# Two layers with product-key experts: only the first tile's queries and routing in front of the experts, the samples last in layer 0

**Trace summary.** How to read it: one execution, slowest core, us unless ns; L and a number is a source line. 1 busy time by engine, 2 the same in 40 slices (tenths; PEclk the granted TensorE clock), 3 DMA queues, 4 the chain that set the end, 5 groups by cost and what they waited for, 6 DMA issues and landing times.

```text
span 2487.2 us, 20142 instructions
## 1 busy us (share of the span) xinstructions
PE 1911.7 (77%) x6151; PEld 935.5 (38%) x6151; DVE 1470.0 (59%) x3338; ACT 560.0 (23%) x1759; POOL 725.6 (29%) x612
## 2 busy tenths in 40 slices
PE   8968289889678777966788768687878578878666
PEld 3456255569333222322333223233322246523221
DVE  0053632128587777377648953765793665556965
ACT  0000222000223223124213321332221122212222
POOL 4000000000445454233334442333442222224442
PEclk9985556699899999988899989788989787789988
DMA  8200100434899999989999999889999799799997
GB/s 288 92 14 1 38 1 0 131 107 136 355 421 421 422 420 399 420 346 408 412 422 421 390 418 367 328 338 408 404 384 404 275 353 346 301 368 388 386 377 301
DMA packets 160437, 759.29 MB, mean 305 GB/s; under 512 B 22205, under 2 KB 63049, under 8 KB 80329
## 3 DMA queue, kind: packets, MB, share of 16 engines
q0 software_dynamic: 84480, 608.21, 60.4%
q1 hardware_dynamic: 75848, 149.80, 16.7%
HBM read 752.35 MB, written 5.60 MB: 305 GB/s over the span
## 4 chain that ended last, share of the span: by engine, by line
DMA 26%; PE 21%; DVE 15%; issue 5%; ACT 2%; SPq 1%; PEldq 1%; POOL 1%; PEld 0%; DVEq 0%; ACTq 0%; POOLq 0%
DMA uv<-in_experts_dram,slots 19%; PE ps L1879 11%; DVE uv L1787 5%; PE ps L502 4%; PE ps L824 2%; DMA last_w<-in_odd_w_in_dram 2%; DMA sample_cache<-in_odd_w_in_dram 2%; PE ps L796 1%; PE ps L657 1%; PEldq L1915 1%; SPq L1494 1%; POOL uv L1769 1%; ACT diag L1855 1%; DVE acc L1801 1%; DMA out_dil_p_dram<-dil_val 1%
## 5 line engine op out<-in xcount | busy, mean ns | idle before, releaser
L1769 POOL DMA_INDIRECT uv<-in_experts_dram,slots x576 | 695.0, 1207 | 1700.3 <-PE ps L1879 1017.0
L1879 PE MATMUL ps<-uv,diag 128*128 128x512 f32 (+1 forms) x1880 | 975.2, 660 | 274.6 <-ACT diag L1855 213.9
L1787 DVE CUSTOM_DVE_ANT_0 uv<-uv,x 128x1024 f32<-128x1024 f32 x512 | 623.0, 1225 | 308.2 <-DMA uv<-in_experts_dram,slots 248.3
L1879 PEld LDWEIGHTS ps<-uv,diag 128*128 128x128 f32 (+1 forms) x1880 | 349.4, 198 | 816.4 <-issue 462.6
L1833 ACT ACTIVATE gelu<-dot 128x2 f32<-128x2 f32 x288 | 58.6, 203 | 1046.1 <-DVE dot L1787 1045.8
L1855 ACT ACTIVATE diag<-const,wgt 128x128 f32<-128x128 f32 (+1 forms) x470 | 165.0, 387 | 9.4
L1842 ACT ACTIVATE wgt<-gate,gelu 128x1 f32<-128x1 f32 x576 | 137.9, 286 | 55.3 <-SPq L1982 17.6
L1801 DVE SCALAR_TENSOR_TENSOR acc<-uv,wgt,acc 128x1024 f32<-128x1024 f32 x101 | 129.4, 1281 | 0.8 <-ACT wgt L1842 0.8
L1787 DVE CUSTOM_DVE_ANT_0 uv<-uv,xs 128x1024 f32<-128x1024 f32 x64 | 78.0, 1224 | 75.7 <-DMA uv<-in_experts_dram,slots 74.4
L425 PE MATMUL ps<-even_w,xT 128*128 128x512 f32 (+3 forms) x240 | 96.9, 559 | 1.0 <-DMA even_w<-in_even_w_in_dram 1.0
L563 PE MATMUL ps<-xT,uv 128*128 128x128 f32 (+1 forms) x768 | 86.2, 275 | 1.6 <-DMA uv<-in_peer_w_q_dram 1.6
(11 more groups left out here) (409 smaller groups left out, 1935.9 us busy)
## 6 DMA issues: line engine op xcount, KB each, us to landing
uv<-in_peer_w_q_dram SPq DMA_DIRECT2D x16, 1024.0 KB, 12.3
sample_cache<-in_cache_dil_kv_dram SPq DMA_DIRECT2D x64, 256.0 KB, 7.7
first_w<-in_odd_w_in_dram SPq DMA_DIRECT2D x12, 1024.0 KB, 11.3
last_w<-in_odd_w_in_dram SPq DMA_DIRECT2D x12, 1024.0 KB, 12.9
sample_cache<-in_odd_w_in_dram SPq DMA_DIRECT2D x12, 1024.0 KB, 15.7
uv<-in_experts_dram,slots POOLq DMA_INDIRECT x576, 11.4
even_w<-in_even_w_in_dram SPq DMA_DIRECT2D x8, 1024.0 KB, 8.6
first_w<-in_peer_w_q_dram SPq DMA_DIRECT2D x8, 1024.0 KB, 9.6
```

Of the source, the lines that this page charges most:

```text
L1769: self.k.nc.gpsimd.indirect_dma_start(out=self.uv[:, s % RING, :], out_offset=None, in_=self.table, in_offset=bass.IndirectOffsetOnAxis(ap ...
L1787: ins = nc.vector.tensor_tensor_reduce(self.uv[:, s % RING, 0:D], self.uv[:, s % RING, 0:D], x, 1.0, 0.0, ALU.mult, ALU.add, self.dot[:, g ...
L1879: last = nc.tensor.matmul(k.bank(c)[0:m, :], self.diag[:, s % RING, 0:m], self.uv[:, s % RING, D + 512 * c:D + 512 * (c + 1)], start=(j == ...
```

**Old kernel.**

- median of three runs: 2486.18 us (2484.42 to 2536.17)
- the profiled execution: 2488.96 us, span 2487.2 us
- busy: TensorE, VectorE, GpSimd, ScalarE: 1911.7, 1470.0, 725.6, 560.0 us
- moved by DMA: 759.29 MB, mean 305 GB/s; the gathers' queue 608.21 MB
- chain that ended last: DMA 26%, TensorE 21%, VectorE 15%
- granted TensorE clock, whole run: 0.864

**Task.**

```python
def peer_ffn(x, w_q, sub_keys, u, v):
    q = (xt @ w_q).reshape(n, PEER_HEADS, 2, PEER_QDIM // 2)
    s = jnp.einsum('nhcd,hckd->nhck', q, sub_keys)
    s1, i1 = lax.top_k(s[:, :, 0], PEER_TOPK)
    s2, i2 = lax.top_k(s[:, :, 1], PEER_TOPK)
    ...
    top, sel = lax.top_k(cand, PEER_TOPK)
    eidx = jnp.take_along_axis(cidx, sel, axis=-1)
    gate = jax.nn.softmax(top, axis=-1)
    ...
    a = gelu(einsum('nhkd,nd->nhk', u[ek], xk))
    return einsum('nhk,nhkd->nd', gk * a, v[ek])

# in each layer
y = layer_norm(ALPHA * y + mixer(y), ln_mix_g, ln_mix_b)
y = layer_norm(ALPHA * y + peer_ffn(y, ...), ln_ffn_g, ln_ffn_b)
```

**Change tried.** The output weights of layer 0 are loaded during the sparse attention, to a place of their own. In front of the experts, the projection with norm covers prompt tiles 0 and 1 only. One block then runs, on each engine in program order, the sub-keys' transposes, this projection, tile 0's transposes, queries and routing, and tile 1's transposes and queries. Queries now come out by rows and are transposed behind it, and the query weights stay in the gathers' ring (8 MB, loaded once for both tiles). Tile 1's routing and the samples' projection, norm, queries and routing become side work of layer 0's first 134 steps, the samples with a load of the query weights of their own. Layer 0 visits tile 0, tile 1, samples, and the windows of layer 1's mixers start earlier.

```diff
+def wait_all(eng, done):
+
+    for sem, n in done:
+        eng.wait_ge(sem, n)
+
+
-def alone(k, *stages, scalar=None, following=()):
+def alone(k, *stages, scalar=None, following=(), loads=None):
 ...
             for part in ("early loads", "sync"):
-                for stage in stages:
+                for stage in loads or stages:
 ...
-def transpose_x(k, name, tiles=(0, 1, 2), banks=ALL_BANKS):
+def transpose_x(k, name, tiles=(0, 1, 2), banks=ALL_BANKS, after=(), by=("vector", "scalar")):
 ...
-def project_wide(k, name, w, groups, out, wbuf, t, banks):
+def project_wide(k, name, w, groups, out, wbuf, t, banks, after=(), by=("vector", "scalar"), resident=False):
-    @stage.on("early loads")
-    def _(sp):
-        for i in range(slots):
-            load(sp, i)
-
-    @stage.on("sync")
-    def _(sp):
-        for i in range(slots, len(pieces)):
-            sp.wait_ge(piece_done, i - slots + 1)
-            load(sp, i)
+    if not resident:
+        @stage.on("early loads")
+        def _(sp):
+            for i in range(slots):
+                load(sp, i)
+
+        @stage.on("sync")
+        def _(sp):
+            for i in range(slots, len(pieces)):
+                sp.wait_ge(piece_done, i - slots + 1)
+                load(sp, i)
 
     @stage.on("tensor")
     def _(pe):
+        wait_all(pe, after)
 ...
-                if i != begun:
+                if i != begun and not resident:
 ...
-def project_out_and_norm(k, name, catT, w_piece, gain, bias, w, gb, z, stats, tiles=(0, 1, 2), banks=ALL_BANKS, before_loads=()):
+def project_out_and_norm(k, name, catT, w_piece, gain, bias, w, gb, z, stats, tiles=(0, 1, 2), banks=ALL_BANKS, before_loads=(),
+                         in_place=False):
 ...
         for i in range(slots):
-            load(sp, i)
+            if not in_place:
+                load(sp, i)
 ...
-            if n == 0:
+            if n == 0 and not in_place:
 ...
             norm_third(k, z[0:r, :], k.x[0:r, t, :], gb[0:r, 0, :], gb[0:r, 1, :])
+            nc.vector.memset(k.pad[:, :], 0.0).then_inc(normed, 1)
 ...
-        alone(k, attention(k, "nsa", items, attention_buffers(k, "nsa", 1024, 512, outer)))
+        bufs = (qs[:, :, :, :].rearrange("p n t d -> p (n t d)").rearrange("p (i w) -> p i w", w=1024),
+                k.sbuf("nsa_probT", [128, 2, 512], ctx=outer), k.sbuf("nsa_small", [128, 4, 3, 4], ctx=outer))
+        alone(k, attention(k, "nsa", items, bufs), load_w_out)
 ...
-VISITS = ((0, 0), (0, 2), (0, 1), (1, 0), (1, 1), (1, 2))
+VISITS = ((0, 0), (0, 1), (0, 2), (1, 0), (1, 1), (1, 2))
 STEPS = [SLOTS // 4 if t == 2 else SLOTS for _, t in VISITS]
 FIRST = [sum(STEPS[:i]) for i in range(len(STEPS) + 1)]
 
 ...
 WINDOWS = (
-    ("route 0 2", FIRST[0], ()),
-    ("route 0 1", FIRST[0] + 60, ()),
+    ("layer 0", FIRST[0], ()),
     ("mixer 0", FIRST[1] + 6, (3,)),
     ("route 1 0", FIRST[3] - 50, ()),
-    ("nothing", FIRST[3] - 10, (3,)),
-    ("mixer 1", FIRST[3] + 6, (3,)),
-    ("route 1 1", FIRST[4] - 44, ()),
-    ("mixer 2", FIRST[4] - 8, (1, 3)),
+    ("mixer 1", FIRST[3] - 10, (3,)),
+    ("route 1 1", FIRST[4] - 54, ()),
+    ("mixer 2", FIRST[4] - 16, (1, 3)),
     ("route 1 2", FIRST[5] - 46, ()),
     ("nothing", FIRST[5] - 10, (3,)),
 )
 ...
 def build(nc, a, o):
 ...
+        w_out = a["even_w_out"][0]
+
+        def even_piece(i, dst):
+
+            if i < 2:
+                return [(dst, w_out[256 * i:256 * (i + 1)].rearrange("(c p) n -> p c n", p=128))]
+            return [(dst[64 * kv:64 * kv + 64], w_out[512 + 256 * kv + 128 * (i - 2):512 + 256 * kv + 128 * (i - 1)]
+                     .rearrange("(g d) n -> d g n", d=HD)) for kv in range(KV)]
+
+        w = nc.alloc_sbuf_tensor_at("even_w_out", [128, KC // 2, 2, D], F32, offset=W_OUT_AT)
+        load_w_out, w_out_in = Stage(k, 0), k.sem("w_out_in")
+
+        @load_w_out.on("sync")
+        def _(sp):
+            pieces = [move for i in range(KC // 2) for move in even_piece(i, w[:, i])]
+            for dst, src in pieces:
+                sp.dma_start(dst, src).then_inc(w_out_in, 16)
+            sp.wait_ge(w_out_in, 16 * len(pieces))
+
+        first_mixer(k, a, o, load_w_out)
         k.fresh_semaphores()
         with ExitStack() as ctx:
             slots = k.sbuf("slots", [128, TILES, SLOTS], U32, ctx)
             gate = k.sbuf("gate", [128, TILES, SLOTS], ctx=ctx)
             xs = k.sbuf("xs", [128, D], ctx=ctx)
             experts = Experts(k, a["experts"], slots, gate, xs, a["ln_ffn_g"], a["ln_ffn_b"], (o["y_prompt"], o["y_sample"]), ctx)
-            r = lambda layer, t, qT, keysT, inner, routed=experts.routed, own=None: route(
-                k, f"route{layer}{t}", layer, t, qT, keysT, slots[:, t], gate[:, t], xs, inner, 0 if routed is None else 2, routed,
-                own)
-            w_out = a["even_w_out"][0]
-
-            def even_piece(i, dst):
-
-                if i < 2:
-                    return [(dst, w_out[256 * i:256 * (i + 1)].rearrange("(c p) n -> p c n", p=128))]
-                return [(dst[64 * kv:64 * kv + 64], w_out[512 + 256 * kv + 128 * (i - 2):512 + 256 * kv + 128 * (i - 1)]
-                         .rearrange("(g d) n -> d g n", d=HD)) for kv in range(KV)]
+            r = lambda layer, t, qT, keysT, inner, routed=experts.routed, own=None, bank0=2, after=(): route(
+                k, f"route{layer}{t}", layer, t, qT, keysT, slots[:, t], gate[:, t], xs, inner, bank0, routed, own, after)
+            work = {"nothing": []}
+            w_q, gain, bias = a["peer_w_q"][0], a["ln_mix_g"][0], a["ln_mix_b"][0]
+
+            def turn_queries(name, rows, qT, r, banks, **how):
+
+                groups = [([rows[0:r, 128 * (i + j):128 * (i + j + 1)] for j in range(4)], qT[:, i:i + 4, :]) for i in range(0, 2 * PH, 4)]
+                return transposes(k, name, groups, banks, **how)
 
             with ExitStack() as first:
-                qT = k.sbuf("peer_qT", [128, 2 * PH, NTOK], ctx=first)
                 keysT = k.sbuf("peer_keysT", [128, 2 * PH, NK], ctx=first)
-                wbuf = experts.uv[:, :, :].rearrange("p s (c n) -> p s c n", n=256)
+                qT_last = k.sbuf("peer_qT1", [128, 2 * PH, 128], ctx=first)
                 with ExitStack() as load:
-                    keys = k.sbuf("peer_keys", [128, 2 * PH, 128], ctx=load)
+                    qT = (k.sbuf("peer_qT0", [128, 2 * PH, 128], ctx=load), qT_last)
+                    rows = k.sbuf("peer_q", [128, 2 * PH * 128], ctx=load)
+                    keys = rows[:, :].rearrange("p (a b) -> p a b", b=128)
+                    out = project_out_and_norm(k, "even_out", k.xT, even_piece, gain, bias, w, experts.gb, experts.z, experts.stats,
+                                               (0, 1), (0, 1, 2, 3), in_place=True)
                     turn = turn_keys(k, "peer_keys", a["peer_sub_keys"][0], keys, keysT, (6, 7))
-                    queries = project_cols(k, "peer_q0", a["peer_w_q"][0], 2 * PH * 128, qT, wbuf, (cols(0),), (0, 1, 2, 3, 4, 5))
-                    with ExitStack() as mix:
-                        w = k.sbuf("even_w_out", [128, 4, 2, D], ctx=mix)
-                        gb, z, stats = experts.gb, experts.z, experts.stats
-                        alone(k, project_out_and_norm(k, "even_out", k.xT, even_piece, a["ln_mix_g"][0], a["ln_mix_b"][0], w, gb, z, stats),
-                              following=(turn, queries))
-                    alone(k, transpose_x(k, "x1"))
-                    alone(k, turn, queries)
-                with ExitStack() as load:
-
-                    first_route, rest = r(0, 0, qT, keysT, load, None), project_cols(
-                        k, "peer_q12", a["peer_w_q"][0], 2 * PH * 128, qT, wbuf, (SMP, cols(1)), (4, 5, 6, 7), ("scalar",))
-                    alone(k, first_route, rest, scalar=(rest, first_route))
+                    chain = []
+                    for t in range(2):
+                        by = ("vector", "scalar") if t == 0 else ("scalar",)
+                        x1 = transpose_x(k, f"x1_{t}", (t,), (4, 5) if t == 0 else (2, 3), out.tile_done[t], ("scalar",))
+                        q = project_wide(k, f"peer_q{t}", w_q, ((0, 2 * PH * 128),), lambda j: rows[:, 512 * j:512 * (j + 1)],
+                                         experts.uv, t, (0, 1, 4, 5) if t == 0 else (0, 1, 2, 3),
+                                         x1.done + turn.done + out.tile_done[t], by, t == 1)
+                        chain += [x1, q, turn_queries(f"peer_qT{t}", rows, qT[t], 128, (6, 7) if t == 0 else (0, 1),
+                                                      after=q.done + turn.done, by=by)]
+                    first_route = r(0, 0, qT[0], keysT, load, None, slice(0, 128), 4, chain[2].done)
+                    alone(k, turn, out, *chain[:3], first_route, *chain[3:], scalar=(turn, out, *chain, first_route),
+                          loads=(turn, chain[1], out))
                 k.side = True
-                work = {"nothing": []}
```

(83 more changed lines are left out.)

**Predicted.** The prediction took one chain to bound the kernel ahead of the experts and the gathers behind it. Front -12, transfers +22, joins +4 and layer 1 -20 gave -6 us, so 2480 us, range 2455 to 2506.

**Outcome.** The edit cost 1.2% of the run time.

The changed kernel is slower: 1.0122 of the time before, 95% interval 1.0091 to 1.0154, about 30 us where 6 us of gain were forecast. The median is 2520.99 us of ten runs (2505.37 to 2526.86). Some executions of the kernel before take about 2% longer than its others, and the ratio leaves them out. The profiled executions span 2515.4 and 2487.2 us.

A forecast was written before the change was run, and what follows sets the result against it.

The forecast's parts named there:

- the forecast had 26: Layer 0's first 134 steps: the samples' side work adds 22 us of transfers and perhaps 4 us of joins.
- The 20 us that layer 1 was to give back: Layer 1's two late mixers: 14 more steps hidden in their windows recover about 20 us of some 35 possible.
- The front: Chain ahead of the experts: first gather near 618 us instead of 629.8, 12 us earlier.
- The estimates for the norm and the queries: Ahead of the experts: first norm starts near 503 us instead of 490.7, queries run from about 515 to 543.
- 68 us behind the queries: Ahead of the experts: scores and routing take 68 us behind the queries, as before, setting the first gather.
- The transfers: Layer 0's first 134 steps: 9.4 MB of query weights, gain and bias at 418 GB/s add 22 us.
- TensorE's extra multiplies still fit: Layer 0's first 134 steps: 96 extra multiplies, 44.0 us, fit beside TensorE's 253 busy of 336 us.
- 4 us of joins: Layer 0's first 134 steps: joins of the samples' moved work add perhaps 4 us.
- The strongest way to end slower: Mixers stretch with their windows, recovering nothing; six side stages stall TensorE's in-order queue: about 2505 us; no chance given.

**Why the prediction was wrong.**

The measured main cause: the samples' output projection, norm, queries and query transposes, moved between layer 0's first 134 expert steps, cost 47 us (ratio 1.0122 with them, 0.9932 without them), where the forecast had 26, and more than the 23 us by which the front became shorter. Built up run by run, the 47 us are 19 for empty stages that only take up steps, 18 more for the 8 MB load, and some 10 more for the rest, TensorE's multiplies among it (the ratios behind these 10, 1.0081 and 1.0122, have intervals that just overlap). The 20 us that layer 1 was to give back did not come either. Part by part:

- **The front, forecast 12 us earlier, came 23.0 us earlier** (606.8 for 629.8 us; the other six kernels with this front had their first gather between 602.0 and 609.9). The estimates for the norm and the queries held: the queries began at 514.45 us, forecast 515. The term that was mis-sized is the routing, taken over as 68 us behind the queries. Of those, 9.40 us were VectorE's wait for an exponential queued on ScalarE behind the other tiles' query copies; in the new order that wait is 0.38 us. This error of 11 us lay on the good side, by luck, and hides a part of the others.
- **The transfers were sized right,** at 22 us. Beside the gathers, 10.49 MB of plain loads moved in the 134 steps, 1.05 MB before: the 9.4 MB of the forecast. With the 8 MB load alone, and nothing read or multiplied, the kernel took 18 us more than with empty stages in its place, and 32 steps took 19.8 us more at a DMA share of 1.01.
- **That TensorE's extra multiplies still fit, at no cost, is a step that failed.** It set 44 us of work against the 83 us in which TensorE is idle over the 336 us before. But the 64 query records stand in steps 64 to 96, where they take turns with the expert steps on TensorE's one queue at 3.75 us for a step, where a gather takes 2.5. With the load taken away these 32 steps still took 96.3 us instead of the 80.1 with empty stages; with a quarter of the multiplies they took 80.7, and the whole kernel 23 us less.
- **The load and the multiplies overlap, so the costs do not add.** Over empty stages, the load alone costs 18 us, the rest of the chain without the load 21 us, both together 28. Hence removing the load alone gave back 7 us only.
- **Putting 4 us of joins for all else that the new stages cost is the other step that failed in layer 0, by the larger amount.** Each piece of side work has a weight, and the weights share out the steps of a window, so the new stages take steps from the two routings. Empty stages with the same weights in their place cost 19 us by themselves: VectorE's work in steps 16 to 48 rose from 65 to 77 us and in steps 112 to 160 from 97 to 117, and the transfers fell from 421 to 376 and from 409 to 378 GB/s. That VectorE holds them is a reading of its busy time (45.7 of 46.6 us in steps 16 to 32), not tested alone. Steps 48 to 112, in which the empty stages end with their joins, took 162.2 us with them and 163.4 without, so the joins cost nothing visible.
- **That layer 1 gives 20 us back is the third step that failed.** The forecast took the longer windows of the two late mixers for 14 more steps hidden behind fixed side work. But the steps come from the same stretch: before, 16 of them ran without side work, in 39.9 us, and afterwards they lie in the windows (14 in the mixers', 2 in that of the routing between them). Steps 278 to 498, with the same gathers and side work, took 844.8 us before and 842.9 after; the steps ahead of them, from 256, took 5.7 us more, and those behind them 5.5 less. Window by window, mixer 1's took 307.7 us with 78 steps before and 312.5 with 84 after, and mixer 2's 405.9 us with 90 steps and 429.4 with 98: there the eight steps cost 23.5 us, their full price. With layer 1's windows set back the kernel took 0.3% more, 8 us, which the intervals don't tell from zero. The idle share of the DMA had been read as time that more steps would fill, and the two windows it was read from ended 28 and 44 us before the mixers' last steps. What bounds the mixers' windows was not tried and stays open.

The sum by the traces: -23.0 + 42.2 (the first 134 steps) + 10.2 (steps 134 to 256) - 1.6 (step 256 to the last gather) + 0.4 (behind the last gather) = +28.2 us, which is 2515.4 less 2487.2. Against the forecast of -6 us, the front is 11 us better, layer 0's steps 26 us worse (52.4 for 26) and layer 1 18 us worse. The strongest way to end slower had been put at 2505 us: the mixers recover nothing, and the side stages stall TensorE's queue. Both came about, but the price was too small, and the pressed routings were not in it.

**What to carry to other kernels.**

Work that is slipped between the steps of a loop must fit into the steps where it stands, engine by engine: divide the extra time by the steps of its own stage, not by the whole window, and ask which engine has a step's worth of slack there. Where a scheduler spreads side work by weights, a new stage also presses the stages beside it, and an empty stage of the same weight measures that price. To size two suspected costs that lie in the same steps, put each of them in alone: taking one of them out shows little while the other still holds the loop.

**What the runs showed of the hardware.**

With empty stages in the samples' place, steps 64 to 96 of the loop moved 421 GB/s at a DMA share of 1.01. With plain loads added beside the gathers, the same steps moved 422 GB/s, and the loads got their bytes only by the gathers' delay: 8.39 MB cost 19.8 us, which is their time at that same rate. The Trainium skill puts the fabric's ceiling at 435 GB/s, in "DMA: Bandwidth & Descriptors", section "Where 436 GB/s comes from"; the rate here stays 3% below it, and the section's lower figure of about 358 GB/s for one core's share of HBM did not bind in these runs of one core.
